# A hybrid attention and retention trunk on eight cores: the opening of the first wide attention tile, its second layer-input product, weight pieces and loads in another order

## The chip, the cores and the metric

The kernel runs on the 8 cores of one Trainium2 chip. Each core takes its own branch of one program by a role number; no core waits for another. The metric is the device time of the slowest core in microseconds, as the median of several runs. Beside it stands one profiled execution, whose trace is read here.

## The reference

Two layers over a prompt of 1024 tokens (8 tiles of 128) and a sample of 64 tokens with a cache of 2048. In each layer (shortened):

```python
u = rms_norm(h, norm_g) @ w_in            # all projections in one
attn = dsa_attention(q, q_idx, w_idx, k_all, v_all, k_idx_all, pos)   # softmax over the 256 best keys of each query
ret = retention(r_q, r_k, r_v, state, pos)
mixed = concat([attn * silu(a_gate), rms_norm(ret) * silu(r_gate)])
h = h + mixed @ w_out
gate = sigmoid(rms_norm(h, ple_norm_g) @ ple_gate)
h = h + gate * (p @ ple_proj)             # p @ ple_proj: the layer-input product, pp below
```

## The kernel before

Each core computes layer 0 for its tiles 0 to t and layer 1 for one or a few of them. Cores 0, 1, 3 and 4 own one tile in layer 1 (`alone`); cores 0 and 3 have all eight tiles and are the longest. A layer runs in stages with a barrier between them. The change is in the last stage of layer 0, the attention stage, on the four cores with `early` true. There tile 0 has been attended in the stage before, and the tiles follow in the order 0, 7, 6, 5, 4, 3, 2, 1. On cores 0 and 3 the first wide tile is thus tile 7 with 1024 keys.

**The order list.** The stage writes one list, `order`, and each engine's block goes through it and does its own part of each entry, in order. `g` counts heads (8 a tile), `n` groups of up to four key tiles (two for a wide tile):

- `QK g`: PE multiplies queries by keys into the one wide PSUM buffer (`products`, L3672); DVE adds the mask, takes the maxima and writes logits to SBUF, which frees the buffer (L3557), then negates them (L3565). QK.0 is done by PE at the end of the stage before.
- `EXP g`: ACT's exponential of the logits (L3476).
- `P g.n`: PE transposes probabilities (L3683), ACT copies their high half (L3513), DVE their low half (L3634), with three PSUM buffers.
- `V g.n`: PE multiplies them by the values (L3699).
- `pp0 u`, `pp1 u`: the two halves of the layer-input product of tile u, six 512-wide products (L3734) into bank 1; `TAKE pp` is ACT's copy out (L3498), and SP spills both halves to memory at `TAKE pp1` (L3410). pp0.0 is done by PE at the end of the stage before (L3065).
- `MT`, `T0`, `T1`: transposes (L3728); `out0`, `out1`: the output projection in quarters (L438); `SEL`: DVE's marks of selected keys for the next tile (L1333 to L1347); `PIN`, `NORM`, `MIX`: small steps.
- `W n`: weight piece n, 128 x 512 f32, 256 KB, is split into two f16 halves: ACT copies the high half (L410), GpSimd makes the low half in two steps (L424, L426). 24 pieces for out1 and the two gate products. They are staged in three buffers: SP loads piece n + 3 at entry W n (L405) and first waits until piece n has been split.

**SP's queue**, in order: pieces 0 to 2; `tile_in(2)`, tile 6's queries and gates (256 KB each, L3384, L3385); `hidden_in(0)` and `hidden_in(1)`, hidden rows (512 KB each, L3395); `load_whole`, layer 1's first query chunk w_iq, unsplit, in two halves of 1 MB (L326); then what the entries ask for: at `PIN 0` the input of the next tile (128 KB, L3401), at each W a piece. Where a load waits, all of SP's later loads wait behind it.

The stage's opening entries before:

```
PIN.0 QK.0 pp0.0 QK.1 pp1.0 QK.2 EXP.0 TAKE.pp0.0 W.0 W.1 EXP.1 TAKE.pp1.0 W.2 EXP.2
P.0.0 P.0.1 QK.3 P.1.0 V.0.0 W.3 P.1.1 QK.4 V.0.1 W.4 EXP.3 MT.0 TAKE.MT.0 P.2.0 V.1.0 W.5
P.2.1 QK.5 V.1.1 W.6 EXP.4 out0.0 P.3.0 V.2.0 W.7 ... P.5.1 QK.8 V.4.1 W.8
```

Of the kernel before, what the change touches and what calls it, by code (L numbers as in the profile page):

```python
# [39 lines left out]
KT = D // P  # L40
# [133 lines left out]
def program(nc, I, O, core, tiles, own_last, rows_half, PS, lasting, sets, spills):  # L174
# [30 lines left out]
    SCORE_AT, at = {}, 0  # L205
# [8 lines left out]
    with ExitStack() as ctx:  # L214
# [29 lines left out]
        alone = not sampled and len(own_last) == 1  # L244
# [73 lines left out]
        def load_whole(sp, layer, c, sem):  # L318

            src, slot = I["w_chunks"][layer, c - 1], SLOT_OF_SOLO[1][c]  # L320
            for x in range(2):
                if slot is None:
                    sp.dma_start(H16[:, x, :, 0:512].bitcast(f32), src.rearrange("p (k x n) -> p x k n", k=KT, x=2)[:, x]).then_inc(sem, 16)
                else:
                    n = KT // 2 * 512
                    sp.dma_start(W16[:, x, slot].rearrange("p k n -> p (k n)").bitcast(f32), src[:, n * x:n * x + n]).then_inc(sem, 16)  # L326
# [174 lines left out]
        for layer in range(DEPTH):  # L501
# [7 lines left out]
            deferred = layer == 0 and not sampled  # L509
# [4 lines left out]
            n_own = len(own)  # L514
# [370 lines left out]
            else:  # L885
# [34 lines left out]
                at = lambda u: tiles[gate_order[u]]  # L920
# [430 lines left out]
            if solo:  # L1351
# [86 lines left out]
                for name in names:  # L1438
                    for q in range(2 if name == "rk1" else 0, 4):
                        atom(("PJ", name, q))  # L1440
                    i = int(name[2:] or 0)
# [1009 lines left out]
            early = n_pieces // 2 if 7 in loads[2] else n_pieces  # L2451
# [189 lines left out]
            ORDER = [own[0]] + own[:0:-1] if n_own > 2 else own[::-1]  # L2641
# [10 lines left out]
            early = closing and alone  # L2652
# [523 lines left out]
            opened = 1 if early else 0  # L3176
# [4 lines left out]
            def groups(t):  # L3181
                n = -(-length(t) // P)
                return [range(a, min(a + 4, n)) for a in range(0, n, 4)]
# [14 lines left out]
            else:  # L3198
# [6 lines left out]
            WIDE = [[("pp1", 0)], [("MT", 0)], [("T0", 0)]] + [[("out0", q)] for q in range(4)] + [[("T1", 0), ("PIN", 0)]] + \  # L3205
                [[("out1", q)] for q in range(4)] + [[], [], [("NORM", 0)], [("pp0", 0)]]
            NARROW = [[("pp1", 0)], [("MT", 0)], [("T0", 0), ("PIN", 0)], [("out0", 0), ("out0", 1)], [("out0", 2), ("out0", 3)],
                      [("T1", 0), ("out1", 0), ("out1", 1)], [("out1", 2), ("out1", 3)], [("NORM", 0), ("pp0", 0)]]
            behind = {"PIN": 0, "pp0": 0, "T0": 2, "T1": 2}

            def fillers_at(i, at):

                steps = [] if at == 0 and i == opened == 1 else WIDE[at] if len(groups(ORDER[i])) == 2 else NARROW[at]
                return [(name, i - behind.get(name, 1), q) for name, q in steps if i >= behind.get(name, 1)]
            pairs = [(g, n) for g, (i, h) in enumerate(work) for n, _ in enumerate(groups(ORDER[i]))]
            order, late, made = [], [], []
# [20 lines left out]
            def weights_to(n):  # L3237

                done = sum(turn[0] == "W" for turn in order)
                order.extend(("W", k) for k in range(done, min(n, n_pieces)))  # L3240
# [17 lines left out]
            def filler(name, u, q):  # L3258
                if name in ("NORM", "PIN"):
                    order.append((name, u))  # L3260
                    return
                if name == "out1" and u == 0:
                    weights_to(KT)
                halved = name[:-1] == "out"
                order.append((name, u, q) if halved else (name, u))
                if not halved or q == 3:
                    made.append(("TAKE", name, u))
# [2 lines left out]
                order.append(("PIN", 0))  # L3270
            for g in range(LOGITS):
                open_head(g)
                if early and g < 2:
                    filler(f"pp{g}", 0, None)
            for g in range(len(late)):
                order.append(late[g])
                order.extend(made[g:g + 1])
                if early:
                    weights_to((2, 3, 3)[g])
            late.clear()  # L3280
            made.clear()

# [92 lines left out]
            with nc.Block() as block:  # L3375
                @block.sync
                def _(sp):
                    nc.sync.sem_clear(numbers(1))
                    def tile_in(i):
                        t, j = ORDER[i], i % 2  # L3380

                        if i - 1 > opened:
                            sp.wait_ge(S("mix"), i - 1 - opened)
                        sp.dma_start(QT[j], q_spill[t]).then_inc(q_in_landed(layer, j)[0], 16)  # L3384
                        sp.dma_start(G[j], g_spill[t]).then_inc(g_in_landed(layer, j)[0], 16)  # L3385

                    def hidden_in(i):
                        t, j = ORDER[i], i % 2
                        if i >= 2:
                            if deferred:  # L3390
                                sp.wait_ge(*y_landed(0, 0, i - 1))
                                sp.wait_ge(S("nhn"), i - 1)
                            else:
                                sp.wait_ge(*y_landed(layer, j, i // 2))
                        sp.dma_start(HR[j][0:rows(t)], h_tile(layer, t)).then_inc(S(f"h_in{j}"), 16)  # L3395

                    def layer_input_in(i):
                        t = ORDER[i]
                        if i:
                            sp.wait_ge(S("part_lo"), i)  # L3400
                        sp.dma_start(PIN[:, 0:2 * rows(t)].rearrange("p (k t) -> p k t", k=2),  # L3401
                                     I["pT"][layer].rearrange("(k p) t -> p k t", p=P)[:, :, tokens(t)]).then_inc(S("p_in"), 16)

                    def spilled(u, name, kept, src, j):

                        w = use[name, u]
                        sp.wait_ge(w.freed, w.n + 1)
                        if u:
                            sp.wait_ge(*y_landed(0, j, u))
                        sp.dma_start(kept[ORDER[u]], src).then_inc(y_landed(0, j)[0], 16)  # L3410

                    def hidden_out(u):
                        t = ORDER[u]
                        sp.wait_ge(S("gp"), 2 * u + 2)
                        sp.dma_start(y_tile(t), HR[u % 2][0:rows(t)]).then_inc(y_landed(layer, u % 2)[0], 16)

                    AHEAD_OF = 3 if early else 5
                    if early:
                        for n in range(AHEAD_OF):
                            load_piece(sp, n)  # L3420
                        tile_in(2)
                    for i in range(min(2, n_own)):
                        hidden_in(i)
                    if not early:
                        layer_input_in(0)
                        for n in range(AHEAD_OF):
                            load_piece(sp, n)
                    if alone and deferred:
                        load_whole(sp, 1, 1, sets[1]["w_iq"])
                    for what in order:  # L3430
                        if what[0] == "W" and what[1] + AHEAD_OF < n_pieces:
                            load_piece(sp, what[1] + AHEAD_OF)
                        elif what[0] == "MIX" and what[1] + 2 < n_own:
                            tile_in(what[1] + 2)
                        elif what[0] == "PIN" and what[1] + 1 < n_own:
                            layer_input_in(what[1] + 1)
                        elif what[:2] == ("TAKE", "pp1") and deferred:
                            spilled(what[2], "pp1", p_spill, PP, 1)
                        elif what[:2] == ("TAKE", "out1") and deferred:
                            spilled(what[2], "out1", h_spill, HR[what[2] % 2], 0)  # L3440
                        elif what[:2] == ("TAKE", "gate1"):
                            hidden_out(what[2])
                            if what[2] + 2 < n_own:
                                hidden_in(what[2] + 2)
                        elif what[0] == "NORM" and deferred and what[1] + 2 < n_own:
                            hidden_in(what[1] + 2)
                    if deferred:

                        t = tiles[gate_order[0]]
                        for j in range(2):  # L3450
                            sp.wait_ge(*y_landed(0, j, stored[t]))
                        sp.wait_ge(S("used"), len(pairs))
                        for dst, kept in ((U[:, 0:D], h_spill), (KIT[:, SEQ:SEQ + D], p_spill)):
                            sp.dma_start(dst, kept[t]).then_inc(sets[0]["h_in0"], 16)
                    if layer or n_all == 1:
                        for j in range(min(2, n_own)):
                            sp.wait_ge(*y_landed(layer, j))

                    sp.wait_ge(s_state_out, 16 * (layer + 1))
# [399 lines left out]
```

## Time and profile before

| | us |
|---|---|
| median of 3 runs | 971.53 (969.85 to 972.74) |
| the profiled execution, its own time | 963.47 |
| its span, core 3 (the slowest) | 962.1 |
| span of core 0 | 956.6 |
| spans of cores 1 and 4 | 898.7, 804.2 |

In the rows below a time is in us from the start of the core's span; a timeline row gives start, duration, engine, source line and operation, the tile written and the tile read, and how many instructions are merged (x). In brackets stands the idle time of the engine just before and what ended it. `SPq` is SP's queue issuing DMAs.

### The profile page before, as it was taken

Reading aid. Unit: us, or ns where it says so; the run is one execution under the profiler, and the core shown is the slowest. Engines: PE = TensorE matmul, PEld = TensorE weight load, DVE = VectorE, ACT = ScalarE, POOL = GpSimd, SP = SyncE. Lnnn points to the kernel's source line nnn. Section 1 sums busy time; section 2 is a strip of 40 time slices with the busy share of each in tenths; the row PEclk is TensorE's granted clock in tenths of the full one; section 3 lists DMA queues with packets and bytes.
Section 4 is the critical chain, followed back from the end, with each engine's and each line's share of the span. In section 5 each row is a group of like instructions: output and inputs, shape, how many; then the busy total and the mean of one; then the engine's idle time right before and its main releaser. Section 6 shows DMA issues by size and latency. Waiting matters only on the chain. (4 is left out here: it accounts for less than half of the span.)

```text
span 962.1 us, 15841 instructions; the slowest of 8 cores (41.1 to 962.1 us)
## 1 busy us (share of the span) xinstructions
PE 881.4 (92%) x5750; PEld 498.6 (52%) x5750; DVE 657.8 (68%) x1404; ACT 487.9 (51%) x936; POOL 313.9 (33%) x488
## 2 busy tenths in 40 slices
PE   2998988999999999997899998999999998999996
PEld 2654434444555555564566665654455554544563
DVE  3868898798988897895888898652566654334431
ACT  4747767984144433334666666641443443566311
POOL 1642324632443444543411221110343322423320
PEclk9999999999999999999999999999999999999999
DMA  6432104452000000105332233321754226332021
GB/s 211 150 93 67 55 12 142 143 187 82 22 23 12 23 12 20 48 2 208 110 121 85 94 105 115 94 67 44 238 180 153 93 95 238 149 114 84 1 88 38
DMA packets 47872, 91.82 MB, mean 95 GB/s; under 512 B 8608, under 2 KB 21152, under 8 KB 45600
## 3 DMA queue, kind: packets, MB, share of 16 engines
q1 hardware_dynamic: 47216, 90.48, 27.9%
q8 instruction: 50, 0.82, 0.3%
q14 instruction: 46, 0.38, 0.1%
q10 hardware_dynamic: 560, 0.15, 0.1%
HBM read 74.02 MB, written 16.52 MB: 94 GB/s over the span
## 5 line engine op out<-in xcount | busy, mean ns | idle before, releaser
L438 PE MATMUL PS<-W,H 128*128 128x512 f16 (+1 forms) x2256 | 497.2, 374 | 8.7 <-DVE H L483 2.2
L438 PEld LDWEIGHTS PS<-W,H 128*128 128x128 f16 x2256 | 217.4, 98 | 237.4 <-issue 5.3
L1309 DVE TENSOR_SCALAR_CACHE_REDUCE KIT<-SC,cand,rank 128x384 bf16<-128x384 f32 (+1 forms) x124 | 107.8, 870 | 3.7 <-PEq L2459 0.6
L1977 PE MATMUL PS<-W,H 128*128 128x512 f16 x384 | 87.9, 382 | 3.1 <-PEq L929 1.7
L424 POOL TENSOR_SCALAR U<-U,cols 128x512 f32<-128x512 f32 (+1 forms) x44 | 32.7, 744 | 146.8 <-ACT W L410 146.5
L410 ACT ACTIVATE W<-U,cols 128x512 f16<-128x512 f32 (+1 forms) x104 | 69.6, 701 | 5.4 <-DVE cols L733 3.0
L1234 ACT ACTIVATE KIT<-SC,st 128x896 bf16<-128x896 f32 (+3 forms) x62 | 67.6, 1090 | 5.6 <-POOL st L1245 3.5
L3634 DVE SCALAR_TENSOR_TENSOR U<-PS,U 128x512 f16<-128x512 f32 (+2 forms) x88 | 50.4, 576 | 26.6 <-ACT U L3513 26.4
L3513 ACT ACTIVATE U<-PS 128x512 f16<-128x512 f32 (+2 forms) x88 | 43.8, 506 | 43.9 <-PE PS L3683 43.9
L1977 PEld LDWEIGHTS PS<-W,H 128*128 128x128 f16 x384 | 37.1, 99 | 47.3 <-issue 4.5
L426 POOL TENSOR_TENSOR W<-U,W 128x512 f16<-128x512 f32 x44 | 57.4, 1305 | 3.7
L3476 ACT ACTIVATE KIT<-KIT,st 128x1024 f32<-128x1024 f32 (+6 forms) x56 | 46.2, 824 | 10.2 <-DVE st L3565 10.2
L417 DVE SCALAR_TENSOR_TENSOR W<-U,cols,W 128x512 f16<-128x512 f32 (+1 forms) x64 | 50.5, 820 | 1.0 <-ACT W L410 1.0
L483 DVE SCALAR_TENSOR_TENSOR H<-PS,H 128x512 f16<-128x512 f32 x64 | 42.4, 684 | 11.2 <-ACT H L477 11.0
L3557 DVE CUSTOM_DVE_ANT_0 KIT<-PS,SC 128x1024 f32<-128x1024 f32 (+6 forms) x56 | 45.7, 815 | 5.0 <-PE PS L3672 4.4
L2330 DVE SCALAR_TENSOR_TENSOR SC<-U,wi,SC 128x384 f32<-128x384 f32 (+5 forms) x42 | 44.1, 1049 | 6.6 <-ACT U L2284 4.3
L3672 PE MATMUL PS<-KP,U 128*128 128x512 f16 (+3 forms) x172 | 39.1, 339 | 8.5 <-DVE st L3557 8.3
L3683 PE MATMUL PS<-ident,KIT 128*128 128x128 f32 x280 | 45.8, 277 | 0.8 <-DVE U L3634 0.5
L2827 POOL TENSOR_TENSOR U<-U,cosT 128x1024 f32<-128x1024 f32 x8 | 18.8, 2355 | 81.1 <-DVE U L2907 81.1
L1643 ACT ACTIVATE KIT<-SC,st 128x1024 bf16<-128x1024 f32 (+1 forms) x31 | 35.6, 1149 | 18.7 <-DVE st L1832 15.5
L2284 ACT ACTIVATE U<-PS 128x384 f32<-128x384 f32 (+5 forms) x48 | 35.7, 758 | 17.2 <-PE PS L2394 14.0
L3699 PE MATMUL PS<-V,U 128*128 128x64 f16 x840 | 38.9, 193 | 4.0 <-DVE U L3634 4.0
(343 smaller groups left out, 1357.9 us busy)
## 6 DMA issues: line engine op xcount, KB each, us to landing
U<-w_chunks SPq DMA_DIRECT2D x104, 256.0 KB, 3.2
W<-w_chunks SPq DMA_DIRECT2D x16, 1024.0 KB, 7.4
U<-x_prompt SPq DMA_DIRECT2D x16, 512.0 KB, 4.7
p_spill<-U SPq DMA_DIRECT2D x8, 512.0 KB, 5.3
h_spill<-U SPq DMA_DIRECT2D x8, 512.0 KB, 2.6
U<-h_spill SPq DMA_DIRECT2D x8, 512.0 KB, 4.6
KIT<-p_spill SPq DMA_DIRECT2D x8, 512.0 KB, 5.9
U<-w_kvi SPq DMA_DIRECT2D x16, 164.0 KB, 4.0
```

The costliest lines, as they stand in the source:

```text
L410: nc.scalar.activation(hi, stage, ACT.Copy, scale=gain).then_inc(S("whi"), 1)
L417: nc.vector.scalar_tensor_tensor(lo, stage, gain, hi, ALU.mult, ALU.subtract).then_inc(S("wlo"), 1)
L426: nc.gpsimd.tensor_tensor(lo, stage, hi, ALU.subtract).then_inc(S("wlo_pool"), 1)
L438: last = nc.tensor.matmul(b.ap[0:r, 0:w], H16[:, x, k, here], slot[:, y, k, 0:w], start=k == 0 and x + y == 0, stop=k == KT - 1 and x == 1)
L1234: nc.scalar.activation(SIGNS[:, 0:length(t)], source(k), ACT.Sign, bias=bound(k), accum_out=tally(k)).then_inc(S("tally"), 1)
L1309: nc.vector.tensor_scalar(MARKS[:, 0:length(t)], tile_scores(j), cand[:, j:j + 1].bitcast(f32), rank[:, j:j + 1], ALU.is_ge, ALU.add, accu ...
L1977: last = nc.tensor.matmul(b.ap, H16[:, x, k, here], slot[:, y, k, :], start=starts and k == ks[0] and x + y == 0, stop=stops and k == ks[- ...
L2330: nc.vector.scalar_tensor_tensor(score, REL[n % 3][:, 0:w], head_weight, score, ALU.mult, ALU.add).then_inc(S("scored"), 1)
L3476: nc.scalar.activation(lg, lg, ACT.Exp, bias=NM[:, g % 4:g % 4 + 1], accum_out=DEN[:, 8 * (i % 2) + h:8 * (i % 2) + h + 1]).then_inc(S("pr ...
L3557: nc.vector.tensor_tensor_reduce(out=lg[:, a:a + w], in0=b.ap[:, 0:w], in1=bias, scale=HD ** -0.5 / (Q_SCALE * K_SCALE), scalar=-3e38, op0 ...
L3634: nc.vector.scalar_tensor_tensor(lo, src, P_SCALE, hi, ALU.mult, ALU.subtract).then_inc(b.freed, 1)
L3683: last = nc.tensor.transpose(b.ap[0:k, j * P:j * P + P], logits(g)[:, kt * P:kt * P + k], ident[:])
```

## The change

Three edits, all under `early`:

1. pp1.0 no longer stands between QK.1 and QK.2. It comes from the table `WIDE` at the first place of the first tile, which puts it and its copy behind V.0.0 and W.3, ahead of P.1.1.
2. W.0, W.1 and W.2 stand one behind each of EXP.0, EXP.1 and EXP.2; before, W.0 and W.1 were behind EXP.0, and W.2 behind EXP.1.
3. On SP, hidden_in(1) and tile_in(2) are issued behind the load of piece 8 (at W.5), and w_iq behind the load of piece 11 (at W.8). Only pieces 0 to 2 and hidden_in(0) stay ahead of the list.

The opening entries after:

```
PIN.0 QK.0 pp0.0 QK.1 QK.2 EXP.0 TAKE.pp0.0 W.0 EXP.1 W.1 EXP.2 W.2
P.0.0 P.0.1 QK.3 P.1.0 V.0.0 W.3 pp1.0 TAKE.pp1.0 P.1.1 QK.4 V.0.1 W.4 EXP.3 ... (as before)
```

```diff
--- before.py
+++ after.py
@@ -3210,7 +3210,7 @@
 
             def fillers_at(i, at):
 
-                steps = [] if at == 0 and i == opened == 1 else WIDE[at] if len(groups(ORDER[i])) == 2 else NARROW[at]
+                steps = WIDE[at] if len(groups(ORDER[i])) == 2 else NARROW[at]
                 return [(name, i - behind.get(name, 1), q) for name, q in steps if i >= behind.get(name, 1)]
             pairs = [(g, n) for g, (i, h) in enumerate(work) for n, _ in enumerate(groups(ORDER[i]))]
             order, late, made = [], [], []
@@ -3270,13 +3270,13 @@
                 order.append(("PIN", 0))
             for g in range(LOGITS):
                 open_head(g)
-                if early and g < 2:
-                    filler(f"pp{g}", 0, None)
+                if early and g == 0:
+                    filler("pp0", 0, None)
             for g in range(len(late)):
                 order.append(late[g])
                 order.extend(made[g:g + 1])
                 if early:
-                    weights_to((2, 3, 3)[g])
+                    weights_to(g + 1)
             late.clear()
             made.clear()
 
@@ -3418,18 +3418,23 @@
                     if early:
                         for n in range(AHEAD_OF):
                             load_piece(sp, n)
-                        tile_in(2)
-                    for i in range(min(2, n_own)):
-                        hidden_in(i)
-                    if not early:
+                        hidden_in(0)
+                    else:
+                        for i in range(min(2, n_own)):
+                            hidden_in(i)
                         layer_input_in(0)
                         for n in range(AHEAD_OF):
                             load_piece(sp, n)
-                    if alone and deferred:
+                    if alone and deferred and not early:
                         load_whole(sp, 1, 1, sets[1]["w_iq"])
                     for what in order:
                         if what[0] == "W" and what[1] + AHEAD_OF < n_pieces:
                             load_piece(sp, what[1] + AHEAD_OF)
+                            if early and what[1] == KT - AHEAD_OF:
+                                hidden_in(1)
+                                tile_in(2)
+                            if early and what[1] == KT:
+                                load_whole(sp, 1, 1, sets[1]["w_iq"])
                         elif what[0] == "MIX" and what[1] + 2 < n_own:
                             tile_in(what[1] + 2)
                         elif what[0] == "PIN" and what[1] + 1 < n_own:
```

## Rows read from the trace of the kernel before

**Rows 1.** Spans and mean granted clock of the two longest cores.
```profile
core 0: 956.6 us, clock 0.994
...
core 3: 962.1 us, clock 0.992
```
**Rows 2.** Core 3's busy time per engine, granted clock and DMA, by stretch.
```profile
442.00:464.00 22.00, 13.88 (x105) 7.75 (x106) 11.37 (x23) 13.05 (x24) 10.21 (x13) 0.90 0.75 281
464.00:486.00 22.00, 22.00 (x211) 14.44 (x210) 20.41 (x36) 12.50 (x23) 7.33 (x7) 0.95 0.22 67
```
**Rows 3.** Waits of core 3, 434 to 475: total us, times, longest.
```profile
ACT W L410 <- DMA U<-w_chunks: 5.3, 2, 4.8
```
**Rows 4.** Stretches of the opening; columns PE, PEld, DVE, ACT, POOL, clock, DMA share, GB/s.
```profile
446.00:448.00 2.00, 2.00 (x6) 0.64 (x5) 0.15 (x1) 1.44 (x3) 1.77 (x3) 0.50 0.77 248
...
442.00:450.00 8.00, 5.44 (x20) 2.33 (x21) 3.12 (x7) 5.00 (x9) 4.21 (x6) 0.79 0.72 247
450.00:458.00 8.00, 5.61 (x67) 3.99 (x66) 4.22 (x9) 2.70 (x5) 1.59 (x2) 1.00 1.02 398
```
**Rows 5.** Timeline of SP's queue, core 3.
```profile
442.40 1.28 SPq L405 DMA_DIRECT2D U<-w_chunks  x3
...
445.62 1.42 SPq L326 DMA_DIRECT2D W<-w_chunks  x2
...
448.04 2.17 SPq L405 DMA_DIRECT2D U<-w_chunks  x2
```
**Rows 6.** Time to landing: pieces (line 405) from 436 to 500, and tile queries.
```profile
DMA to landing us min/median/max: 2.4/3.2/10.5
...
U<-q_spill SPq DMA_DIRECT2D x2, 256.0 KB, 4.8
```
**Rows 7.** Timeline of ACT, core 3.
```profile
443.82 1.15 ACT L3476 ACTIVATE KIT<-KIT,st 128x1024 f32<-128x1024 f32 x1 [2.68 <-DVE st L3565]
...
445.44 0.62 ACT L410 ACTIVATE W<-U 128x512 f16<-128x512 f32 x1
...
446.62 0.63 ACT L410 ACTIVATE W<-U 128x512 f16<-128x512 f32 x1 [0.56 <-DMA U<-w_chunks]
...
447.16 1.13 ACT L3476 ACTIVATE KIT<-KIT,st 128x1024 f32<-128x1024 f32 x1
...
452.26 1.55 ACT L3513 ACTIVATE U<-PS 128x512 f16<-128x512 f32 x3
...
458.59 0.63 ACT L410 ACTIVATE W<-U 128x512 f16<-128x512 f32 x1 [4.78 <-DMA U<-w_chunks]
...
461.82 0.59 ACT L3513 ACTIVATE U<-PS 128x512 f16<-128x512 f32 x1
```
**Rows 8.** Timeline of DVE, core 3: maxima of QK.1, QK.4 and QK.7.
```profile
444.73 1.22 DVE L3557 CUSTOM_DVE_ANT_0 KIT<-PS,SC 128x1024 f32<-128x1024 f32 x1 [0.94 <-PE PS L3672]
...
460.34 1.22 DVE L3557 CUSTOM_DVE_ANT_0 KIT<-PS,SC 128x1024 f32<-128x1024 f32 x1
...
475.87 1.22 DVE L3557 CUSTOM_DVE_ANT_0 KIT<-PS,SC 128x1024 f32<-128x1024 f32 x1
```
**Rows 9.** Timeline of PE, core 3.
```profile
445.60 2.62 PE L3734 MATMUL PS<-WP,U 128*128 128x512 f16 x6 [0.91 <-ACT U L3498]
...
448.01 1.60 PE L3672 MATMUL PS<-KP,U 128*128 128x512 f16 x4
...
461.62 1.04 PE L3672 MATMUL PS<-KP,U 128*128 128x512 f16 x4 [3.16 <-DVE st L3557]
...
477.24 0.92 PE L3672 MATMUL PS<-KP,U 128*128 128x512 f16 x4
...
490.66 1.46 PE L3734 MATMUL PS<-WP,U 128*128 128x512 f16 x6
```
**Rows 10.** Timeline of ACT, core 0: its waits for weight pieces.
```profile
443.28 1.28 ACT L410 ACTIVATE W<-U 128x512 f16<-128x512 f32 x2 [1.69 <-DMA U<-w_chunks]
...
454.53 0.63 ACT L410 ACTIVATE W<-U 128x512 f16<-128x512 f32 x1 [4.67 <-DMA U<-w_chunks]
```

## The prediction

> **What bounds the kernel now.** I read the spans of the cores first. The cores run separate programs with no wait between them, so the slowest sets the time: core 3 at 962.1 us, with core 0 5.5 us behind it [rows 1]. The profiled execution took 963.47 us, 1.4 more than core 3's span; the median of the runs shown is 971.53, 8.1 above it. I work against core 3's span and carry the difference to the median.
>
> Next the busy time by stretches of core 3, around the attention stage of layer 0, whose first wide tile (tile 7) starts at 442. From 442 to 464 no engine is full: PE 13.88 of 22 us, DVE 11.37, ACT 13.05. From 464 to 486 PE is busy throughout and DVE for 20.41 of 22 [rows 2]. So the stage's opening is a chain of waits, and what follows is held by PE and DVE together. A microsecond taken out of the opening moves the rest forward, but only by the smaller of what PE and DVE gain.
>
> Then the waits in the opening. The longest that is not one engine waiting for another in turn is ACT's copy of a weight piece (W, line 410), which waits for a DMA: 5.3 us in two waits, the longest 4.8 [rows 3]. In the timeline this is W.3: ACT finishes the copies of P.0.0, P.0.1 and P.1.0 (three from 452.26, 1.55 us), then stands 4.78 us until 458.59 [rows 7]. ACT is in order, so P.1.1's copy, EXP.3 and P.2.0's copy stand behind it; DVE waits for P.1.1's copy, takes the maxima of QK.4 only at 460.34 [rows 8], and PE, which has one wide buffer for logits, starts QK.5 at 461.62 after 3.16 us of idleness [rows 9].
>
> Last the queue: SP issued piece 3 at 448.04 [rows 5], so it was 10.5 us under way. Ahead of it since 442.40 stood three pieces (0.79 MB), tile 6's queries and gates (0.52), two hidden tiles (1.05), the two whole halves of w_iq (2.10) and an input tile (0.13): 4.6 MB. The DMA moved 247 GB/s from 442 to 450 and, with its engines full, 398 from 450 to 458 [rows 4]: 1.98 MB by 450, the other 2.6 and the piece itself by 457.3, which is about where W.3 got its data. The median piece of the stage landed in 3.2 us, the slowest in 10.5 [rows 6].
>
> **Part 1, the loads behind.** Ahead of piece 3 there now stand the three pieces, hidden_in(0) and the input tile, 1.44 MB. At the 247 GB/s of that stretch [rows 4] they are in by about 448.2. Piece 3's issue waits for the split of piece 0, whose copy stays where it is (445.44 [rows 7]), so it is issued at 448.04 as before and lands at about 451.3. ACT wants it at 452.6 (below). The wait is gone, with 1.3 us to spare.
>
> **Part 2, the new order on ACT.** Before: EXP.0, pp0's copy, W.0, W.1, EXP.1, pp1's copy, W.2, EXP.2, P.0.0. After: EXP.0, pp0's copy, W.0, EXP.1, W.1, EXP.2, W.2, P.0.0. On PE pp1.0 leaves its place between QK.1 and QK.2 and goes behind V.0.0. Step by step from the moment that does not change, DVE's maxima of QK.1 at 444.73 [rows 8], done with their negation (1.42 us in all) at 446.15:
>
> - PE can start QK.2 at 446.0, when the buffer is free (448.01 before [rows 9]). The granted clock was 0.50 in 446 to 448 [rows 4], the lower level (1.2 GHz), where six products took 2.62 us [rows 9], 0.44 each; so I take QK.2's four at 1.7 us and not 1.03: done at 447.9. DVE's maxima of it run to 449.4.
> - EXP.1 starts at 446.2 (447.16 before [rows 7]), W.1 behind it at 447.3, its data there since 446.6 [rows 7].
> - EXP.2 starts at 449.4 and takes 1.14, W.2 0.55, so P.0.0's copy starts at 451.1, against 452.26: **1.2 us gained**. This one now carries W.2 ahead of it, which is the price of the move, 0.55 us.
> - Three copies to 452.6, W.3 (0.53) to 453.1. On DVE the low halves follow 0.6 behind each copy; V.0.0 starts at 452.45, pp1.0 at 452.8. Its six products took 2.62 us at the lower level, and the same form takes 1.46 at the full one [rows 9]; I take 1.46, since the level was full from 450 to 458 [rows 4]: done at 454.3. So its copy on ACT starts at 454.3, P.1.1's at 454.8, W.4 at 455.3, EXP.3 at 455.9, MT.0's copy at 457.0, P.2.0's at 457.5, against 461.82 [rows 7]: **4.3 us gained**. Of the 4.8 us of W.3's wait and the 1.2 before it, ACT gives back 1.2 to the wait for pp1.0 and 0.5 to its copy.
> - DVE: QK.4 is on PE from 454.5 to 455.6; the maxima start at 456.0 behind P.1.1's low half, against 460.34 [rows 8]: 4.3. QK.5 starts at 457.3 against 461.62: 4.3.
>
> Had QK.2 run at the full level, the maxima of it would start 0.8 us sooner and all behind them too: 5.1. That is the upper end of this part.
>
> **Part 3, what carries on.** PE gains more than DVE here: its clock was 0.95 as a mean over 464 to 486 [rows 2], since the level had fallen again with the gap at 458 to 461.6, and that gap is gone. But QK.8 stands at 477.24 right behind DVE's maxima of QK.7 (475.87 plus 1.22 is 477.09) [rows 8, 9], so DVE decides from there. Of DVE's 1.6 us not busy in 464 to 486 [rows 2] some is waiting for PE, which is now ahead; I take 0.3 of it. 4.3 plus 0.3 is **4.6 us** for core 3; none of it to all of it gives 4.3 to 5.9. Behind 486 nothing waits for a fixed time, so the rest of the core's program moves by the same.
>
> **Part 4, what the moved loads now collide with.** They issue behind piece 8, which waits for the split of piece 5. W.5 is at 458.0; from a copy's start to the next load's issue passed 2.6 us for piece 0 (445.44 to 448.04) [rows 5, 7], so piece 8 is issued at about 460.9 and tile 6's queries at 461.8. Such a load landed in 4.8 us [rows 6], at 466.6; QK.8 wants them at 472.6. The cover is 6 us. On SP the moved issues cost about 0.45 us each and nothing behind them is wanted sooner. Hidden tile 1 is wanted later still. The 2.1 MB of w_iq go out at about 476 behind piece 11; they fill 5.3 us at 398 GB/s, and the weight pieces behind are asked for one per several pairs. w_iq is first used in layer 1. pp1's spill is issued some 5 us later and nothing reads it for 30 us. I price all of this at nothing; without cover, each microsecond that the queries are late past 472.6 costs one.
>
> A rule that speaks against the change: PE's cold stretch ended, before, in a dense burst: pp1.0 from 445.60, QK.2 from 448.01, whose last products are already faster (1.60 us for four), and eight transposes [rows 9]. The Trainium skill (TensorE: Matmul & The Clock Gate, "Part 1: The HAM clock gate") has it that the default state is throttled and that activity releases the throttle; by it a thinner burst could stay slow longer. The trace agrees that the level fell after gaps and rose in a burst.
>
> **The rivals.**
>
> - *The lower level lasts* to QK.5 because pp1.0 has left the burst. Then pp1.0 costs 1.1 more, P.1.1's transposes 0.4 and QK.4 0.8, of which P.1.1's low half on DVE hid 0.4: 1.9 in all. The gain falls from 4.3 to 2.4: 969.1 us. For it: PE now has more idle time between its steps from 444 on. Against: QK.2 and eight transposes still fill PE from 446.0 to 449.4, and before, PE was busy for only 5.61 of the 8 us from 450 to 458 and stayed at the full level [rows 4].
> - *The piece is slow for another reason* than what stands ahead of it. Then W.3 still starts at 458.6, and pp1's copy, 0.5 us, is behind it: 972.0. For it: core 0's first piece, with nothing ahead, made ACT wait 1.69 us [rows 10]. Against: 4.67 us on core 0 for W.3, nearly core 3's figure, and the full DMA engines.
> - *The moved loads come late* (the one that ends slower): tile 6's queries are held at SP behind piece 5's split, and DMA traffic holds them on. It decides only from 477.2, 15.4 us from issue, where the longest landing in this stretch was 10.5. If QK.8 had to wait to 481, the end is 4 us later: 975.5.
> - *The gain is taken back later*, since the stage behind is a balance of PE and DVE and the clock level falls at other places: half of it left, 969.2, within the noise.
>
> **How the numbers follow.** Forecast: 971.53 - 4.6 = 966.9 us (958.9 for the profile). Its chance 0.60; its own range, from 3.3 to 6.3 gained (core 3's 4.3 to 5.1 with the spread of the runs shown), is 965.2 to 968.3. Lower level lasts 0.12; taken back later 0.17; slow piece 0.06; late loads 0.05. What a measurement of this kernel can tell from no change is about 0.3%, 2.9 us. Faster takes the forecast and a little of the two partial cases: 0.62; same the rest of those and the slow piece: 0.32; slower 0.06. The range goes from 963.5 (both levels in favour, and the runs' own spread of 1.7 below the median) to 971.0 (the partial cases).
>
> **What the profile after would show.** ACT's wait for w_chunks at W.3 gone and piece 3 landing in 3 to 4 us; EXP.2 ahead of W.2, P.0.0's copy 7.3 us after EXP.0's start (8.4 before); P.2.0's copy 13.7 after it (18.0 before); QK.8 28.8 after it (33.4 before), with no wait for queries; the rest of core 3 shifted by the same 4.6 us. I am wrong if W.3 still waits for its data, if PE stays at the lower level past 450, if QK.8 waits for a DMA, or if the shift at QK.8 is not there at the end.

## The result and the profile after

Over 17 runs each the changed kernel took 966.77 us (median) against 970.78; 966.9 was forecast. The ratio, from which runs with a disturbed clock on a die are left out here and below, is 0.9953, 95% interval 0.9937 to 0.9969: 3.0 to 6.1 us less.

The spans of its profiled execution alone would mislead. Core 3 is 2.7 us shorter than in [rows 1], but core 0 is 5.1 us longer and ends last:

```profile
core 0: 961.7 us, clock 0.978
...
core 3: 959.4 us, clock 0.989
```

Core 0 reached the first exponential of the stage (EXP.0) at 444.6 instead of 439.9, so it had lost 4.7 us before it came to any changed instruction. The same stretch of core 0, first in the kernel before, then in the changed one (columns as in rows 4), shows the lower granted clock:

```profile
100.00:200.00 100.00, 91.03 (x477) 42.67 (x475) 82.23 (x144) 79.18 (x127) 40.77 (x61) 0.99 0.35 102
```
```profile
100.00:200.00 100.00, 92.64 (x468) 43.05 (x467) 81.32 (x141) 78.06 (x124) 39.09 (x57) 0.94 0.34 101
```

So I measure from EXP.0's start on each core. From there the changed stage is the same on both cores, and shorter. To its span's end core 3 needs 513.7 us from EXP.0, 4.6 less than before (518.3). Core 0 needs 517.1 after 516.7: it gave the stage's gain away behind the stage, where its granted clock was 0.93 from 719.5 to 800.2 (0.99 before).

| us after EXP.0's start | before, core 3 | forecast | after, core 3 | before, core 0 | after, core 0 |
|---|---|---|---|---|---|
| EXP.2 | 7.3 | 5.6 | 5.6 | 7.3 | 5.6 |
| copy of P.0.0 | 8.4 | 7.3 | 7.2 | 8.4 | 7.2 |
| copy of P.2.0 | 18.0 | 13.7 | 13.6 | 17.9 | 13.6 |
| QK.8 on PE | 33.4 | 28.8 | 28.4 | 32.6 | 28.4 |
| last exponential of the stage | 199.3 | | 194.2 | 198.5 | 194.2 |

ACT's waits for weight pieces, 436 to 477, against 5.3 us in [rows 3]:

```profile
ACT W L410 <- DMA U<-w_chunks: 0.2, 1, 0.2
```

The timeline of ACT on core 3, which answers to [rows 7]. W.3 (454.37) follows the three copies without a gap; what stands there instead is 1.14 us for pp1.0:

```profile
445.69 1.15 ACT L3481 ACTIVATE KIT<-KIT,st 128x1024 f32<-128x1024 f32 x1 [2.69 <-DVE st L3570]
...
451.27 1.15 ACT L3481 ACTIVATE KIT<-KIT,st 128x1024 f32<-128x1024 f32 x1 [1.35 <-DVE st L3570]
...
452.94 1.54 ACT L3518 ACTIVATE U<-PS 128x512 f16<-128x512 f32 x3
454.37 0.64 ACT L410 ACTIVATE W<-U 128x512 f16<-128x512 f32 x1
456.14 0.60 ACT L3503 ACTIVATE U<-PS 128x512 f32<-128x512 f32 x1 [1.14 <-PE PS L3739]
...
459.34 0.60 ACT L3518 ACTIVATE U<-PS 128x512 f16<-128x512 f32 x1
```

SP's queue, against [rows 5]: only a hidden tile and the input stand between the first pieces and piece 3 (450.25). Tile 6's queries go out at 463.71, w_iq at 478.05. Then the time to landing of the pieces, whose slowest took 10.5 us in [rows 6]:

```profile
444.27 1.28 SPq L405 DMA_DIRECT2D U<-w_chunks  x3
...
450.25 7.05 SPq L405 DMA_DIRECT2D U<-w_chunks  x4
457.34 0.43 SPq L3410 DMA_DIRECT2D p_spill<-U  x1
...
463.71 0.44 SPq L3384 DMA_DIRECT2D U<-q_spill  x1
...
478.05 0.90 SPq L326 DMA_DIRECT2D W<-w_chunks  x2
```
```profile
DMA to landing us min/median/max: 2.4/3.4/4.9
```

PE on core 3, against [rows 9]. QK.2 and QK.3 (1.89 and 1.91 us) ran at the lower level, pp1.0 (454.65) at the full one; QK.5 starts 13.6 us after EXP.0 (17.8 before):

```profile
447.89 1.89 PE L3677 MATMUL PS<-KP,U 128*128 128x512 f16 x4 [1.33 <-DVE st L3562]
...
451.27 1.91 PE L3677 MATMUL PS<-KP,U 128*128 128x512 f16 x4
...
454.65 1.46 PE L3739 MATMUL PS<-WP,U 128*128 128x512 f16 x6
...
459.32 1.03 PE L3677 MATMUL PS<-KP,U 128*128 128x512 f16 x4
...
474.05 0.92 PE L3677 MATMUL PS<-KP,U 128*128 128x512 f16 x4
```

DVE's maxima of QK.4 and QK.7, against [rows 8]: QK.8 still follows DVE by 0.15 us.

```profile
457.87 1.21 DVE L3562 CUSTOM_DVE_ANT_0 KIT<-PS,SC 128x1024 f32<-128x1024 f32 x1
...
472.68 1.22 DVE L3562 CUSTOM_DVE_ANT_0 KIT<-PS,SC 128x1024 f32<-128x1024 f32 x1
```

The stretches (columns as in rows 4): the granted clock was at the lower level from 446.6 to 453.4 here, 6.8 us, and before from 445.7 to 449.1, 3.4 us. The last line is the opening as a whole, against [rows 2]: PE busy 18.35 of the 22 us instead of 13.88, DVE 14.99 instead of 11.37. The two windows are only roughly the same, since EXP.0 starts 1.9 us later here, and a part of PE's busier time is the lower level, at which the same products take longer.

```profile
448.00:450.00 2.00, 2.00 (x7) 0.98 (x7) 0.20 (x2) 1.92 (x4) 1.56 (x2) 0.50 0.91 321
450.00:452.00 2.00, 2.00 (x9) 1.50 (x9) 1.20 (x3) 0.73 (x1) 1.92 (x3) 0.50 0.43 141
452.00:454.00 2.00, 1.82 (x7) 0.99 (x5) 0.46 (x1) 2.00 (x6) 0.86 (x3) 0.63 0.38 115
```
```profile
442.00:464.00 22.00, 18.35 (x141) 11.31 (x140) 14.99 (x30) 16.05 (x29) 13.90 (x16) 0.84 0.49 151
```

### The profile page after: what moved, and what is told of

It is laid out like the page before. It is cut to its first block and busy times, and to the rows that moved or that the text cites. A ratio compares the mean times of both kernels' runs of the same rounds, so it can differ in the third digit from the quotient of the medians.

```text
span 961.7 us, 15834 instructions; the slowest of 8 cores (40.0 to 961.7 us)
## 1 busy us (share of the span) xinstructions
PE 893.8 (93%) x5750; PEld 502.7 (52%) x5750; DVE 657.8 (68%) x1403; ACT 487.6 (51%) x936; POOL 313.1 (33%) x488
## 5 line engine op out<-in xcount | busy, mean ns | idle before, releaser
L438 PE MATMUL PS<-W,H 128*128 128x512 f16 (+1 forms) x2256 | 506.7, 379 | 9.0 <-DVE H L483 2.0
L477 ACT ACTIVATE H<-PS 128x512 f16<-128x512 f32 x64 | 35.9, 591 | 13.6 <-PE PS L1146 5.4
```

The source lines that it names most:

```text
L438: last = nc.tensor.matmul(b.ap[0:r, 0:w], H16[:, x, k, here], slot[:, y, k, 0:w], start=k == 0 and x + y == 0, stop=k == KT - 1 and x == 1)
```

## The experiments

They ran on three chips, A, B and C. There core 0 ended last in most runs and had a mean clock of 0.96, which spread the program's times over 20 us and more. So the intervals of the whole program's ratios (last column) are too wide to order the experiments, and the ratios expected below are neither shown nor refuted. Core 3 kept a clock of 0.985 or more in nearly all runs, and no core waits for another, so I compare core 3's spans over those runs, and only on one chip. The error is that of the mean.

| core 3's span, mean (runs) | chip A | chip B | chip C | program's ratio to before (95%) |
|---|---|---|---|---|
| before | 967.3 ± 0.3 (17) | 966.3 ± 0.4 (17) | 965.8 ± 0.4 (13) | |
| changed | | 960.1 ± 0.3 (5) | | 0.9861 (0.9681 to 1.0042) |
| changed | | | 959.5 ± 0.4 (10) | 0.9953 (0.9919 to 0.9987) |
| loads_only | 961.1 ± 0.4 (6) | | | none |
| order_only | 966.8 ± 0.3 (4) | | | none |
| wiq_only | | 959.8 ± 0.5 (10) | | 1.0005 (0.9931 to 1.0079) |
| tiles_only | | 962.7 ± 0.5 (7) | | 0.998 (0.9859 to 1.01) |
| w2_behind | 959.7 ± 0.9 (5) | | | 0.9874 (0.9787 to 0.9961) |
| w2_again | | | 960.0 ± 0.7 (6) | 0.985 (0.9765 to 0.9935) |
| pp1_later | 961.2 ± 0.3 (10) | | | 0.993 (0.9865 to 0.9995) |
| late_queries | | 974.0 (1) | | none |

The gaps do not hang on core 0's clock. In the few runs in which that was 0.985 or more too, core 3 took 967.4 before (3 runs), 959.8 with loads_only and 966.0 with order_only (1 each) on chip A, and 966.1 before (6) and 960.3 changed (3) on chip B. With core 0 at its clock of 0.96 the loads shorten it too: 977.8 ± 1.1 before and 970.6 ± 1.1 changed on chip C; on chip A 980.4 ± 1.2 before, 974.7 ± 2.1 with loads_only, 986.0 ± 1.0 with order_only (3 runs), which is longer than before.

**The loads alone.** The order list of before, SP's block of after:

```diff
-                        tile_in(2)
-                    for i in range(min(2, n_own)):
-                        hidden_in(i)
+                        hidden_in(0)
...
+                            if early and what[1] == KT - AHEAD_OF:
+                                hidden_in(1)
+                                tile_in(2)
+                            if early and what[1] == KT:
+                                load_whole(sp, 1, 1, sets[1]["w_iq"])
```

> The order list of before (pp1.0 between QK.1 and QK.2, W.0 and W.1 behind EXP.0) with the three loads moved behind pieces 8 and 11. Theory 1: what stood ahead of piece 3 in SP's queue is the whole cause; W.3 no longer waits for its data, P.2.0's copy comes 13.9 us after EXP.0's start on core 3 (18.0 before, 13.65 in the changed kernel) and QK.8 28.7 us after it (33.4 and 28.4); ratio to before 0.9955. Rival: the order carries at least a quarter of the gain; then QK.8 stands at 29.7 or later and the ratio is 0.9965 or more.

Core 3 is 6.2 us shorter. In the trace W.3 (454.56) stands right behind the copies, P.2.0's copy 13.8 us after EXP.0 (446.38), QK.8 28.5, and the last exponential 194.3 (194.2 in the changed kernel). Theory 1 holds: the loads are the whole gain, within the errors. In this trace the lower level came later, at QK.4, and MT.0's copy waited 1.83 us for PE:

```profile
454.56 0.64 ACT L410 ACTIVATE W<-U 128x512 f16<-128x512 f32 x1
...
459.68 0.60 ACT L477 ACTIVATE H<-PS 128x512 f16<-128x512 f32 x1 [1.83 <-PE PS L3733]
460.18 0.59 ACT L3518 ACTIVATE U<-PS 128x512 f16<-128x512 f32 x1
```

**The order alone.** The order list of after, SP's block of before:

```diff
-                if early and g < 2:
-                    filler(f"pp{g}", 0, None)
+                if early and g == 0:
+                    filler("pp0", 0, None)
...
-                    weights_to((2, 3, 3)[g])
+                    weights_to(g + 1)
```

> The new order list with the loads of before. Theory 1: W.3 still waits for piece 3, which lands about 14.7 us after EXP.0's start, and pp1's copy now stands behind it: P.2.0's copy at 18.5 us, QK.8 at 33.8; ratio 1.0005, no change to be told. Rival (the order matters by itself): QK.8 a microsecond or more earlier than 33.4, ratio 0.999 or less.

Core 3: 0.6 us below before, with errors of 0.3 each: not told from no change. W.3 waits, longer than in any trace before it, since ACT comes to it sooner and the piece lands 15.8 us after EXP.0; P.2.0's copy is at 19.5 and QK.8 at 34.7, each a microsecond later than expected:

```profile
462.80 0.63 ACT L410 ACTIVATE W<-U 128x512 f16<-128x512 f32 x1 [7.81 <-DMA U<-w_chunks]
```

**w_iq alone moved**, on the kernel before:

```diff
-                    if alone and deferred:
+                    if alone and deferred and not early:
...
+                            if early and what[1] == KT:
+                                load_whole(sp, 1, 1, sets[1]["w_iq"])
```

> The kernel before with w_iq alone moved behind piece 11. 2.49 MB stay ahead of piece 3. Theory 1 (bytes ahead of piece 3): it lands about 4.3 us sooner than before, 10.0 us after EXP.0's start, just when ACT asks for it, so W.3 waits 0 to 0.8 us and QK.8 stands at 28.7 to 29.3 on core 3 (33.4 before). Rival (the number of transfers ahead, not their bytes): W.3 still waits 3 us or more.

**The tile loads alone moved**, on the kernel before:

```diff
-                        tile_in(2)
-                    for i in range(min(2, n_own)):
-                        hidden_in(i)
+                        hidden_in(0)
...
+                            if early and what[1] == KT - AHEAD_OF:
+                                hidden_in(1)
+                                tile_in(2)
```

> The kernel before with hidden_in(1) and tile_in(2) alone moved behind piece 8, w_iq still ahead. 3.54 MB stay ahead of piece 3. Theory 1: W.3 waits about 1 to 2.5 us (4.8 before), QK.8 at 30 to 31. Rival (number of transfers): three of the five transfers are gone, so W.3 waits less than 0.5 us.

W.3's copy in the two, wiq_only first:

```profile
454.83 0.63 ACT L410 ACTIVATE W<-U 128x512 f16<-128x512 f32 x1 [1.43 <-DMA U<-w_chunks]
```
```profile
457.35 0.63 ACT L410 ACTIVATE W<-U 128x512 f16<-128x512 f32 x1 [2.39 <-DMA U<-w_chunks]
```

From EXP.0's start piece 3 was used at 9.7 and 12.0 us, so bytes ahead of it, 2.5, 3.5 and 4.6 MB, go with 9.7, 12.0 and 14.8 to 15.8 us. The number of transfers ahead does not: 8 in wiq_only, 7 in tiles_only, 10 before. In tiles_only piece 3 was also issued later (6.0 us after EXP.0's start, 4.2 in wiq_only), but the DMA engines were busy for 0.87 of the time or more from 446.5 until it landed, so the bytes ahead and not the issue set the time. wiq_only waits more than I expected (1.43), but for QK.8 that did not matter (27.7, against 28.7 to 29.3); QK.8 in tiles_only is at 30.0, as expected. Core 3 is 6.5 us shorter with w_iq alone moved, as much as in the changed kernel, and 3.6 with the tile loads alone. The two are not additive: once piece 3 is there in time nothing more is to be had.

**W.2 off the chain**, on the changed kernel:

```diff
-                    weights_to(g + 1)
+                    weights_to(min(g + 1, 2))
```

> The changed kernel with W.2 moved from behind EXP.2 to behind the copies of P.0.0, P.0.1 and P.1.0. Theory 1 (W.2 stands on the chain for 0.55 us): P.0.0's copy at 6.7 us after EXP.0's start on core 3 instead of 7.25, QK.8 at 27.8 instead of 28.4; ratio to before about 0.9948. Rival (hidden, since DVE or the wait for pp1.0 decides): QK.8 stays at 28.3 to 28.4.

> w2_behind once more, beside the changed kernel. Theory 1: W.2 off the chain is worth 0.55 us, half of it in the time; core 3's span 0.3 to 0.8 us below the changed kernel's. Rival: no difference, since where the lower clock level falls in the opening (0 to 0.9 us) is larger than the edit.

P.0.0's copy came at 5.9 us after EXP.0 in both traces and P.2.0's at 12.3. That is 0.5 sooner than in the changed kernel where QK.2 ran at the same level (6.4 and 12.8, chip B below). But piece 2 is now split later, so pieces 5 to 7 come later, and ACT waits for a piece at W.6 or W.7: 1.79 us in w2_behind, 1.14 and 2.39 in w2_again. QK.8 stands at 27.5, where it is in that trace of the changed kernel too, and at 30.1. Core 3 is 0.5 us above the changed kernel on chip C, within the errors: no gain to be seen, and the second rival's outcome, with waits for later pieces that neither expectation named. Chip A has no run of the changed kernel beside w2_behind. w2_again, two copies of ACT:

```profile
461.08 0.72 ACT L410 ACTIVATE W<-U,cols 128x512 f16<-128x512 f32 x1 [1.14 <-DMA U<-w_chunks]
...
465.81 0.72 ACT L410 ACTIVATE W<-U,cols 128x512 f16<-128x512 f32 x1 [2.39 <-DMA U<-w_chunks]
```

**pp1.0 one place later** besides:

```diff
+                if i == opened == 1 and at < 3:
+                    steps = ([], [("pp1", 0)], [("MT", 0)])[at]
```

> As w2_behind, and pp1.0 one place later, behind V.0.1, with MT.0 behind V.1.0. Theory 1: ACT's wait for pp1.0 (1.14 us in the changed kernel) goes and P.1.1's copy comes at 9.2 us after EXP.0's start instead of 10.95, but PE then has pp1.0 and MT.0 ahead of QK.5, which starts at 13.9 instead of 13.6; QK.8 between 27.8 and 28.4. Rival (the wait for pp1.0 cost a full microsecond): QK.8 at 27.0 or earlier.

P.1.1's copy comes at 8.4, 2.6 us sooner than in the changed kernel, and QK.8 at 28.2: nothing of it arrives. ACT no longer waits for pp1.0, but its product and MT.0 now stand ahead of QK.5 on PE, which starts at 13.3 (12.3 in w2_behind). So it is likely that the product's time is paid at either place; no run tells the two apart. Core 3's span, 961.2, is 1.5 ± 1.0 us above w2_behind on the same chip.

**The changed kernel again**, on chips B and C:

> The changed kernel as it is, beside the others of this call on one chip, so that core 3's span can be set against that of the kernel before. If the loads are the whole gain (theory 1), its core 3 is within 1 us of that with the loads moved alone, 6 us below before. Rival: the new order adds to it, 1.5 us or more below the loads alone.

> The changed kernel once more, on the chip of the next. QK.8 at 27.5 to 28.4 on core 3.

Core 3 is 6.1 ± 0.5 and 6.3 ± 0.6 us shorter than before, the same as with the loads alone. In the trace on chip B QK.2 ran at the full level: EXP.2 is at 4.7 us after EXP.0 (445.30) instead of 5.6, P.2.0's copy at 12.8, QK.8 at 27.5:

```profile
450.03 1.15 ACT L3481 ACTIVATE KIT<-KIT,st 128x1024 f32<-128x1024 f32 x1 [0.60 <-DVE st L3570]
...
458.10 0.60 ACT L3518 ACTIVATE U<-PS 128x512 f16<-128x512 f32 x1
```

On chip C QK.8 was at 28.3. There the lower level lasted 3.4 us, over QK.2 and a part of QK.3, and ACT waited 1.13 us for a piece at W.7, so late pieces are not wholly gone from the changed kernel either.

**The kernel before again:**

> The kernel before itself, profiled again beside the changed one. On core 3 the piece of W.3 has been seen to land 14.7 us after EXP.0's start here and 15.8 in order_only. If the DMA rate in the opening varies by run, W.3's wait is 4.8 to 6.5 us here, QK.8 stands at 33.4 to 35, and the 6 us by which core 3 of the changed kernel was shorter than before in the last calls (forecast 4.6) are the larger wait and a lower clock level falling elsewhere. Rival: the opening is as in the first trace (QK.8 at 33.4 within 0.2) and the other 1.1 us come from behind it.

W.3 waited 6.9 us on core 3 and 7.2 on core 0 (4.8 and 4.7 in the first trace), more than the 4.8 to 6.5 expected. Of the 2.1 us by which it waited longer on core 3, 1.6 come from ACT being there sooner: QK.2 ran at the full level, and the three copies start 6.9 us after EXP.0 and not 8.4. Only 0.5 come from the piece, used at 15.3 instead of 14.8. P.2.0's copy accordingly came at 18.5, 0.5 later than in the first trace. QK.8 came at 35.1, and the last exponential at 201.0 (199.3): behind the wait PE was at the lower level for 6.8 us (463.9 to 470.7) and not for 3.4 (462.8 to 466.3), and QK.5 took 1.89 us for 1.04. So before's opening is up to 1.7 us longer than in the trace that I read; in the changed kernel QK.8 moved by 0.9 between three traces. Behind the stage this execution was slower for another reason (core 3's clock 0.971), and its span is not used.

```profile
453.44 1.55 ACT L3513 ACTIVATE U<-PS 128x512 f16<-128x512 f32 x3
461.88 0.63 ACT L410 ACTIVATE W<-U 128x512 f16<-128x512 f32 x1 [6.89 <-DMA U<-w_chunks]
```

**The queries made late**, on the changed kernel:

```diff
                             if early and what[1] == KT - AHEAD_OF:
                                 hidden_in(1)
-                                tile_in(2)
                             if early and what[1] == KT:
                                 load_whole(sp, 1, 1, sets[1]["w_iq"])
+                                tile_in(2)
```

> The changed kernel with tile 6's queries and gates issued behind piece 11 and w_iq, instead of behind piece 8. This is the forecast's rival of late loads, made to happen. They are issued about 33.4 us after EXP.0's start, 5 us past the moment at which QK.8 wants them, and land behind 2.1 MB, at 39 to 41; QK.8 starts there (28.4 in the changed kernel), PE waits for a DMA, and core 3's program ends 10 to 12 us later than the changed kernel's. Rival: PE and DVE have other work behind to fill the wait, and less than 6 us reach the end.

QK.8 starts 40.0 us after EXP.0 (446.3), as expected, and all of the wait reaches the end: the last exponential is 14.0 us later than in the first trace of the changed kernel and core 3's span 13.9 above its mean, 12.4 for the wait and the rest in what follows, where PE at first ran at the lower level (QK.8 1.68 us for 0.92). 10 to 12 were expected, and this is one run.

```profile
486.34 1.68 PE L3677 MATMUL PS<-KP,U 128*128 128x512 f16 x4 [12.43 <-DMA U<-q_spill]
```

## Why the prediction was right, point by point

- **The number, and what of it was luck.** 966.77 us against 966.9, in the range of 963.5 to 971.0. The sum was core 3's, carried to the median by the difference of the runs shown. But core 0 ended last in 13 of the 16 changed runs that count. When core 0 ends last, the measured time of such a run is 4.6 to 5.3 us above its span, and when core 3 ends last by 2 us or more, 1.4 to 1.7. By the first, before's 970.78 is a span of core 0 near 966; by the second it would be one of core 3 of 969.1 or more, which only two of 47 undisturbed ones on chips A to C reach. So, as an estimate, core 0 set most of before's runs too. The number came out because the same wait stood on core 0 (4.67 us [rows 10]) and core 0 gained nearly as much in the stage (4.3 us at its end). The prediction did not add that up.
- **The bound and the cause.** Right. W.3's wait for piece 3 was the opening's loss, and it came from the bytes ahead of it in SP's queue: it goes with the loads alone (6.2 us on core 3), and shrinks with the bytes when a part of them is moved. The Trainium skill (DMA: Bandwidth & Descriptors, "Queues, rings and completion order") says that a DMA engine takes the descriptors of a ring in order; these runs agree, with piece 3 used at 9.7, 12.0 and 14.8 us behind 2.5, 3.5 and 4.6 MB. That the order gives nothing by itself (0.6 ± 0.4) and nothing that can be seen on top (6.1 and 6.3 with it, 6.2 without) is shown too; my sum had given it 1.2 us at P.0.0 and taken the same back at pp1.0.
- **Part 1.** Piece 3 was issued at 450.25, 4.6 us after EXP.0's start (4.2 forecast), and was there at W.3, 8.7 us after it (8.8 forecast).
- **Part 2.** EXP.2, P.0.0 and P.2.0 came within 0.1 us of the forecast. The case of QK.2 at the full level (5.1) is chip B's trace, with 5.2 gained at P.2.0 against the first trace of before.
- **Part 3.** The sum's term "0.3 of DVE's small waits" measured about 0.7 in the first pair of traces: 4.3 became 5.1 at QK.8. But 0.4 of it is one of DVE's selection instructions (line 1339) that took 1.07 us before and 0.68 after, and that is chance and not the change: it took 0.68 in the second trace of before as well and 1.00 in the changed kernel on chip C. That leaves 0.3. On core 0, where the line took 0.68 in both, 4.3 at P.2.0 was 4.2 at QK.8, so the term was nothing there. The gain stood at the stage's end (5.1 on core 3, 4.3 on core 0). Core 3 then gave 0.5 back to the end of its span, which leaves the 4.6 of the forecast.
- **A mis-sized term.** I read before's opening from one execution. In its second trace W.3 waited 6.9 and 7.2 us, not 4.8, and QK.8 came 1.7 us later (35.1). Of these 1.7 us 0.5 are the piece itself; the other 1.2 arose behind P.2.0's copy, while PE was at the lower level twice as long. What I took for the wait's size was partly QK.2 at the lower level, which brought ACT to W.3 1.6 us later. A spread of this size fits core 3's gain of 6.1 to 6.3 us on chips B and C where I had 4.6, but two traces do not show that it is the cause. The whole program gained 4.6 in the result's runs. Of before only one of these has spans on record, and why core 0's gain at like clocks lay between 2.5 and 9.6 us on chips B and C stays open.
- **Part 4.** The cover held. Tile 6's queries were issued 18.0 us after EXP.0 (forecast 18.0) and QK.8 waited for no DMA. late_queries shows what the cover hides: past it QK.8 came 11.6 to 12.5 us later and the span was 13.9 longer, somewhat more than a microsecond for each.
- **The rival of the lower level.** Half of it came: PE stayed at the lower level to 453.4, which I had named as a sign that I would be wrong. It cost little. Only QK.3 and P.1.0 fell in the longer part, ACT's copies followed each other without a gap, and pp1.0 ran at the full level. On chip C, where the level lasted 3.4 us instead of 6.8, P.2.0's copy came at 13.3 for 13.6, and those 0.3 us are what QK.2 took less (1.56 for 1.89). The place and length of the level go with the execution and not with the place of pp1.0: 6.8 us, 3.4 us and not at all in this stretch over three traces of the changed kernel, and at QK.4 in loads_only. QK.8 was at 27.5 to 28.4 in the three, the least where the level stayed full; on chip C the wait at W.7 is in it too. The Trainium skill (TensorE: Matmul & The Clock Gate, "What's actually happening") says that the level follows how busy the engine has lately been. In the first pair of traces it fell after idle times of PE of 1.86 and 0.91 us (before) and of 1.86 us (changed), and rose while PE was busy without a gap, which agrees. But PE was busy without a gap ahead of the rise in both, from 445.6 to 449.1 before and from 447.9 to 453.4 in the changed kernel. So the traces don't show that a thinner burst kept it low, as the prediction's rule had it; why it stayed low longer is open.
- **The other rivals.** That piece 3 is slow for a reason of its own is refuted by loads_only. Late loads did not happen. A gain taken back did not happen on core 3, but for the 0.5 us above; on core 0 of the profiled execution a lower clock behind the stage cost as much as the stage had gained.

## What to carry to other kernels

In this queue a 256 KB piece, issued behind 4.6 MB, came when these were through, 10.5 us later. So a small piece that is wanted every few microseconds should not stand behind megabytes that are wanted later. Count the bytes ahead of the first load that an engine waits for: here one 2.1 MB load for the next layer still made ACT wait 2.4 us when the other loads were moved; moved alone, it left 1.4 us of the wait and gave core 3 the whole gain. When an edit does two things, time each by itself: here the reordering of four entries gave nothing.

Measure a change from an event just ahead of it on an undisturbed core, and take a second trace of the kernel before: how long an engine waits also depends on when it comes. The spans of one profiled execution each would have said that core 0 had lost 5 us.

## What was not expected of the hardware

The same transfers took nearly the same time in each execution: the 256 KB piece behind 4.6 MB was used 14.8 us after EXP.0's start in the first trace of before, 15.3 in the second and 15.8 in order_only. From 1.5 us ahead of EXP.0 to 14.7 behind it the DMA moved 332, 321 and 315 GB/s. The wait that ACT shows for it varied more, 4.8, 6.9 and 7.8 us, since ACT came to it 10.0, 8.4 and 8.0 us after EXP.0: in the first trace QK.2 ran at PE's lower level, in the other two at the full one, and order_only has one copy less ahead.

A die's cores need not be slowed together. In the changed kernel's trace on chip C cores 0 and 1 had a granted clock of 0.79 to 0.82 from 160 to 320 us of their spans, and core 3 of the same die 1.00. The traces of loads_only, order_only and wiq_only show the same, for 120 to 160 us. Most of their mean clock of 0.96 beside core 3's 0.99 comes from there. Core 0's span was 958.9 us in the run of before on chip C in which its mean clock was 0.989, and 974 to 985 in the twelve at 0.96.
